# Seven block products in place of eight for three pairs of gate and up tiles, in three of four feed-forward blocks

**Profiler page.** The page is one execution under the profiler, slowest core; times in us unless marked ns, Lnnn a source line. Parts: engine busy times, 40 slices in busy tenths (PEclk is TensorE's granted clock), DMA queues, the critical chain, the costliest instruction groups (busy, mean ns, idle before and its releaser), DMA issues.

```text
span 2093.8 us, 30817 instructions
## 1 busy us (share of the span) xinstructions
PE 1901.5 (91%) x11879; PEld 1398.8 (67%) x11879; DVE 1324.0 (63%) x2207; ACT 808.7 (39%) x1287; POOL 603.5 (29%) x650
## 2 busy tenths in 40 slices
PE   6999888898777777789999998999999999989999
PEld 4997854443222222238888788888889888778887
DVE  4877796776677667556456675465457554676454
ACT  3336333222112211115445473354444544575443
POOL 1000267777777777742000004340000000020000
PEclk9999999999999999999999999999999999999999
DMA  9983599999999999987553330055555555415563
GB/s 353 353 294 94 182 350 407 409 409 409 410 409 409 409 410 407 409 340 226 182 192 127 101 101 4 25 176 185 188 175 166 182 193 181 156 63 184 182 194 106
DMA packets 255567, 510.36 MB, mean 244 GB/s; under 512 B 14810, under 2 KB 173228, under 8 KB 252380
## 3 DMA queue, kind: packets, MB, share of 16 engines
q1 hardware_dynamic: 177898, 233.95, 34.2%
q0 software_dynamic: 74416, 270.83, 32.7%
q10 hardware_dynamic: 3138, 4.00, 0.6%
HBM read 507.68 MB, written 1.05 MB: 243 GB/s over the span
## 4 chain that ended last, share of the span: by engine, by line
PE 60%; DMA 17%; POOL 8%; DVE 8%; issue 4%; ACT 3%; ACTq 0%; SPq 0%; DVEq 0%; POOLq 0%
PE bank_pair L759 23%; PE bank_pair L442 12%; PE bank_pair L793 11%; DMA hf<-in_peer_v,aux 6%; POOL big L1977 6%; DMA big<-in_peer_v,aux 5%; PE bank_pair L1849 2%; DMA aux<-in_peer_u,aux 2%; DMA big<-in_peer_u,aux 2%; PE bank_pair L2719 2%; DMA big<-in_w_mod 1%; POOL hf L1977 1%; POOL aux L1977 1%; DVE big L2095 1%; PE bank_pair L808 1%
## 5 line engine op out<-in xcount | busy, mean ns | idle before, releaser
L353 DVE TENSOR_TENSOR w_lo<-w_raw,w_hi 128x2048 fp32r<-128x2048 f32 x196 | 449.2, 2293 | 257.8 <-ACT w_hi L348 257.5
L348 ACT ACTIVATE w_hi<-w_raw 128x2048 fp32r<-128x2048 f32 x196 | 374.4, 1911 | 219.1 <-PE bank_pair L759 106.5
L1849 PE MATMUL bank_pair<-big 128*128 128x512 f32 x676 | 335.5, 620 | 93.9 <-DMA big<-in_peer_v,aux 85.4
L1849 PEld LDWEIGHTS bank_pair<-big 128*128 128x128 f32 x676 | 115.7, 190 | 291.4 <-DMA big<-in_peer_v,aux 196.8
L2095 DVE SCALAR_TENSOR_TENSOR big<-big,bank_pair 128x1024 f32<-128x1024 f32 x172 | 209.8, 1220 | 128.6 <-DMA big<-in_peer_u,aux 127.8
L759 PE MATMUL bank_pair<-w_hi,hh 128*128 128x512 f32 x704 | 277.5, 396 | 1.8 <-DVE x L1653 1.7
L759 PE MATMUL bank_pair<-w_lo,hh 128*128 128x512 f32 x704 | 273.1, 390 | 0.0
L759 PE MATMUL bank_pair<-w_hi,hl 128*128 128x512 f32 x704 | 265.6, 390 | 0.2 <-DVE hl L694 0.2
L1977 POOL DMA_INDIRECT big<-in_peer_v,aux x172 | 166.9, 970 | 67.0 <-PE bank_pair L1849 30.4
L1977 POOL DMA_INDIRECT big<-in_peer_u,aux x172 | 162.5, 945 | 74.6 <-issue 46.7
L442 PE MATMUL bank_pair<-hh,w_hi 128*128 128x256 f32 x560 | 160.7, 287 | 1.4 <-DVE w_lo L353 0.7
(11 more groups left out here) (516 smaller groups left out, 3339.2 us busy)
## 6 DMA issues: line engine op xcount, KB each, us to landing
w_raw<-in_ffn_w_in SPq DMA_DIRECT2D x176, 512.0 KB, 4.7
w_raw<-in_ffn_w_out SPq DMA_DIRECT2D x44, 1024.0 KB, 4.9
big<-in_w_mod SPq DMA_DIRECT2D x24, 1024.0 KB, 7.9
w_raw<-in_w_in SPq DMA_DIRECT2D x22, 1024.0 KB, 9.5
w_raw<-in_rwkv_w_rkv SPq DMA_DIRECT2D x12, 1024.0 KB, 5.2
w_raw<-in_peer_w_query SPq DMA_DIRECT2D x8, 1024.0 KB, 5.9
w_raw<-in_w_kv SPq DMA_DIRECT2D x8, 1024.0 KB, 5.5
w_raw<-in_w_out SPq DMA_DIRECT2D x4, 1024.0 KB, 5.1
```

The costliest lines, as they stand in the source:

```text
L348: act.activation(to, w_raw[i][:, :], ACT.Copy).then_inc(S("w_hi"), 1)
L353: dve.tensor_tensor(lo, w_raw[i][:, :], hi.bitcast(F32), ALU.subtract).then_inc(S("w_lo"), 1)
L1849: mm = pe.matmul(bank[4 + 2 * tt + half][:, :], diag[:, r % VDIAGS, :], ring_rows[turn % RROWS][:, half * 512:(half + 1) * 512], start=(r ...
```

**Timings so far.**

| what | value |
|---|---|
| time of three runs | median 2175.6 us (2167.16 to 2177.21) |
| profiled execution, from its first to its last instruction | 2093.8 us |
| TensorE busy | 1901.5 us (91% of the span) |
| VectorE busy | 1324.0 us (63%) |
| ScalarE busy | 808.7 us (39%) |
| GpSimd busy | 603.5 us (29%) |
| mean granted TensorE clock | 0.987 |
| chain that ended last | TensorE 60%, DMA 17%, GpSimd 8%, VectorE 8% |

**Computes.**

```python
def swiglu(h, w_in, w_out):
    gate, up = jnp.split(h @ w_in, 2, axis=-1)
    return (jax.nn.silu(gate) * up) @ w_out

x = x + 0.5 * swiglu(rms_norm(x, ffn_norm[l, 0]), ffn_w_in[l, 0], ffn_w_out[l, 0])
```

**Change tried.** In the feed-forward blocks 0, 1 and 3, the tiles 2 and 3, 5 and 6, 8 and 9 are taken as pairs. For such a pair the raw weights are four blocks of 128x2048: b11 and b12 are the gate and up columns for the first half of the inputs, b21 and b22 those for the second half. The result has four quarters, gate and up for each of two groups of 128 tokens. They are made from seven block products (the identity of Strassen and Winograd), three on raw weight blocks and four on sums of weight blocks (t1 to t4), with 12 matmuls each; the direct way has eight. The weight sums are made by VectorE, each as one operation on 128x2048, and each of the seven blocks is split into high and low as its own slot of the ring. Four sums of token blocks are made once for each feed-forward block and split as well. Partial sums that two quarters share leave PSUM through five additions of 128x512 by VectorE. A pair has nine slots with its two down slots, where two ordinary tiles have six. The raw blocks are loaded to four tiles outside the ring, and the loops over tiles are unrolled in these three blocks. Block 2 is as before. Left out of the diff are the loads, the semaphore counts, the arguments for bank pairs and some of ScalarE's part.

```diff
+WIDE_FFNS = (0, 1, 3)
...
+FFN_UNITS = {f: [("R", i) for i in range(FTILES)] if f not in WIDE_FFNS else
+             [("R", 0), ("R", 1), ("S", 2), ("R", 4), ("S", 5), ("R", 7), ("S", 8), ("R", 10)] for f in range(4)}
+def ffn_slots(f):
+    units, slots = FFN_UNITS[f], []
+    for at, (kind, tile) in enumerate(units):
+        before = [("o", t) for t in range(units[at - 1][1] if at else 0, tile)]
+        if kind == "R":
+            slots += [("g0", tile), ("g1", tile)] + before
+        else:
+            slots += [(step, tile) for step in ("b11", "t1", "t2", "b21", "t3")] + before + [("t4", tile), ("b22", tile)]
+    return slots + [("o", FTILES - 1)]
...
+        wide_raw = {"b11": bigs(0), "b12": bigs(1), "b21": bigs(2), "b22": bigs(3),
+                    "t1": hf[:, :, :].rearrange("p k t -> p (k t)"), "t2": bigs(0), "t3": bigs(1), "t4": bigs(2)}
...
+            def block(tile, step, b, a_hi, a_lo, start, stop):
+                n = SLOT[f, step, tile]
+                pe.wait_ge(S("w_lo"), n + 1)
+                wh, wl = (w[n % WRING][:, :].rearrange("p (k c) -> p k c", k=4) for w in (w_hi, w_lo))
+                for k in range(4):
+                    for m, (a, w) in enumerate(((a_hi, wh), (a_hi, wl), (a_lo, wh))):
+                        mm = pe.matmul(bank[b][:, :], a[:, k, :], w[:, k, :], start=(start and k == 0 and m == 0),
+                                       stop=(stop and k == 3 and m == 2), skip_group_check=True)
+                mm.then_inc(S("slot_done"), 1)
+            def of_tokens(tt, half):
+                return [a[:, 4 * half:4 * half + 4, tt * P:(tt + 1) * P] for a in (hh, hl)]
+            def of_sums(i):
+                return token_hi[:, i, :, :], token_lo[:, i, :, :]
+            def wide_products(tile):
+                w = wide_number(f, tile)
+                def summed(count):
+                    pe.wait_ge(S("ffn_sum"), EARLIER["ffn_sum"] + 5 * w + count)
+                block(tile, "b11", 0, *of_tokens(0, 0), True, False)
+                pe.wait_ge(S("token_sum"), EARLIER["token_sum"] + WIDE_FFNS.index(f) + 1)
+                block(tile, "t1", 3, *of_sums(0), True, False)
+                block(tile, "t2", 1, *of_sums(1), True, False)
+                pe.wait_ge(S("gate_copy"), EARLIER["gate_copy"] + w + 1)
+                block(tile, "b21", 0, *of_tokens(0, 1), False, True)
+                summed(1)
+                block(tile, "t3", 1, *of_sums(2), False, False)
+                n = SLOT[f, "o", tile - 1]
+                down_wait(n, tile - 1)
+                for part in range(4):
+                    mm = down(n, n % WRING, False, False, part)
+                mm.then_inc(S("slot_done"), 1)
+                summed(2)
+                block(tile, "t4", 1, *of_tokens(1, 1), False, True)
+                summed(3)
+                block(tile, "b22", 3, *of_sums(3), False, True)
+            def wide_turn(tile):
+                pe.wait_ge(S("ffn_mult"), FTILES * f + tile + 2)
+                for q in range(2):
+                    for a in range(2):
+                        for tt in range(TT):
+                            mm = pe.transpose(bank[1 + 2 * q][:, a * T + tt * P:a * T + (tt + 1) * P],
+                                              wide_up[tt][:, (2 * q + a) * P:(2 * q + a + 1) * P], ident[:, :])
+                    mm.then_inc(S("ffn_turned"), 1)
+            def wide_down(tile):
+                n = SLOT[f, "o", tile]
+                down_wait(n, tile)
+                for part in range(4):
+                    mm = down(n, n % WRING, False, False, part, tile)
+                mm.then_inc(S("slot_done"), 1)
+            def ordinary_products(tile):
+                n = SLOT[f, "g0", tile]
+                gate_up(n, 0, n % WRING, (0, 2))
+                wide_turn(tile - 2)
+                gate_up(n + 1, 1, (n + 1) % WRING, (0, 2))
+                wide_down(tile - 2)
+                wide_down(tile - 1)
+                turn_act(tile, 2)
...
+            if f in WIDE_FFNS:
+                for tile in (2, 5, 8):
+                    wide_products(tile)
+                    if tile < 8:
+                        ordinary_products(tile + 2)
+                n = SLOT[f, "g0", FTILES - 1]
+                gate_up(n, 0, n % WRING, (0, 2))
+                wide_turn(8)
+                gate_up(n + 1, 1, (n + 1) % WRING, (0, 2))
+                wide_down(8)
+                n += 1
+                down_wait(n + 2, FTILES - 2)
+                if f == 3:
+                    turn_residual(0)
+                    turn_residual(1)
...
+            if f in WIDE_FFNS:
+                act.wait_ge(S("token_sum_hi"), EARLIER["token_sum_hi"] + 2 * WIDE_FFNS.index(f) + 1)
+                act.activation(over_big[4][:, :], bigs(5), ACT.Copy).then_inc(S("token_sum_hi"), 1)
...
+                for tile in (2, 5, 8):
+                    at = SLOT[f, "b11", tile]
+                    hi.upto(at + 2)
+                    gate_copy(tile)
+                    hi.upto(at + 3)
+                    if tile > 2:
+                        act_round(tile - 1, 2)
+                    hi.upto(at + 5)
+                    wide_silu_out(tile, 0)
+                    hi.upto(at + 9)
+                    wide_silu_out(tile, 1)
+                    hi.upto(at + 10)
+                    wide_round(tile)
+                    hi.upto(at + 11)
+                    silu(tile + 2, SLOT[f, "g0", tile + 2], (0, 2))
+                    if tile < 8:
+                        hi.upto(at + 13)
...
+            def token_sums():
+                o(dve.tensor_tensor(token_flat, hh[:, :, :].rearrange("p k t -> p (k t)").bitcast(F32),
+                                    hl[:, :, :].rearrange("p k t -> p (k t)").bitcast(F32), ALU.add))
+                o.wait()
+                a11, a21, a12, a22 = (fm(token_flat)[:, 4 * half:4 * half + 4, tt * P:(tt + 1) * P]
+                                      for half in range(2) for tt in range(TT))
+                first, second, third, fourth = (token_sum[:, i, :, :] for i in range(4))
+                o(dve.tensor_tensor(first, a21, a22, ALU.add))
+                o(dve.tensor_tensor(third, a11, a21, ALU.subtract))
+                o.wait()
+                o(dve.tensor_tensor(second, first, a11, ALU.subtract))
+                o.wait()
+                o(dve.tensor_tensor(fourth, a12, second, ALU.subtract))
+                o.wait()
+                dve.sem_inc(S("token_sum_hi"), 1)
+            def token_rest():
+                dve.wait_ge(S("token_sum_hi"), EARLIER["token_sum_hi"] + 2 * WIDE_FFNS.index(f) + 2)
+                dve.tensor_tensor(over_big[7][:, :], bigs(5), over_big[4][:, :].bitcast(F32), ALU.subtract)\
+                   .then_inc(S("token_sum"), 1)
+            def wide_sum(step, tile):
+                if step == "t1":
+                    wide_landed(dve, "b11", f, tile)
+                    wide_landed(dve, "b12", f, tile)
+                    if tile > 2:
+                        dve.wait_ge(S("w_lo"), SLOT[f, "t1", tile - 3] + 1)
+                        wide_summed(dve, "t4", f, tile - 3)
+                    minuend, other = "b12", "b11"
+                elif step == "t2":
+                    wide_landed(dve, "b22", f, tile)
+                    wide_summed(dve, "t1", f, tile)
+                    dve.wait_ge(S("w_lo"), SLOT[f, "b11", tile] + 1)
+                    minuend, other = "b22", "t1"
+                elif step == "t3":
+                    wide_summed(dve, "t1", f, tile)
+                    minuend, other = "b22", "b12"
+                else:
+                    wide_landed(dve, "b21", f, tile)
+                    wide_summed(dve, "t2", f, tile)
+                    dve.wait_ge(S("w_lo"), SLOT[f, "b21", tile] + 1)
+                    minuend, other = "b21", "t2"
+                dve.tensor_tensor(wide_raw[step], wide_raw[minuend], wide_raw[other], ALU.subtract)\
+                   .then_inc(S("wide_sum"), 1)
+            def partial(tile, count):
+                home, part, b, step = ((wide_up[0], wide_silu[1], 1, "t2"), (wide_up[1], wide_silu[1], 1, "t3"),
+                                       (wide_up[1], wide_up[1], 3, "t3"), (wide_silu[1], wide_silu[1], 1, "t4"),
+                                       (wide_up[0], wide_up[0], 3, "b22"))[count - 1]
+                dve.wait_ge(S("slot_done"), SLOT[f, step, tile] + 1)
+                before = EARLIER["ffn_sum"] + 5 * wide_number(f, tile)
+                if count == 1:
+                    dve.wait_ge(S("gate_copy"), EARLIER["gate_copy"] + wide_number(f, tile) + 1)
+                if count in (3, 4):
+                    dve.wait_ge(S("ffn_sum"), before + count - 1)
+                dve.tensor_tensor(home, part, bank[b][:, :], ALU.add).then_inc(S("ffn_sum"), 1)
+            def wide_mult(tile):
+                dve.wait_ge(S("ffn_sum"), EARLIER["ffn_sum"] + 5 * wide_number(f, tile) + 5)
+                for tt in range(TT):
```

(133 more changed lines are left out.)

119 lines of the change are left out of this document (74 added, 45 removed).

**Outcome.** The kernel now needs 1.9% more time.

The changed kernel takes 2211.4 us (median of four runs, 2209.59 to 2212.95) where the kernel before takes 2171.4 us on the same chip: a ratio of 1.0191, with a 95% interval of 1.0168 to 1.0214. It is slower by 40 us.

The account below looks back on a forecast made before the run. TensorE was taken as gapless in the feed-forward stretches, with VectorE left almost no slack and stalling it: 2175.6 - 24 (saved products) + 29 (group stalls) + 20 (block starts) = 2200 us; predicted 2199 us, range 2181 to 2221.

Parts of the forecast that it names:

- The gain, 24 us for nine products fewer: Feed-forward pairs: each of nine saves one product of 12 matmuls, 2.7 us on TensorE, 24 us in all.
- The work that VectorE gains, some 20 us in a group: Three more splits, four sums, five additions and costlier multiplies bring VectorE from 24.93 to near 45 of about 50 us.
- The wait ahead of t3, 2.9 us in each of nine groups: Between the low parts of t2 and t3, VectorE has 8.25 us of work, TensorE 5.4: a stall of 2.9 us.
- The further 0.4 us that the forecast had ahead of t2: In each group, the two sums ahead of t2 cost TensorE another 0.4 us of stall.
- The block starts, 20 us of waits: Token sums, t1 and token rest delay tile 1's split: about 3.8 us stall, 2.8 at first t2; 6.6 x 3 = 20.
- a group so gives back 3.3 for 2.7 saved: Per group, stalls of 2.9 and 0.4 us against 2.7 us saved by one product; nine groups net +5 us.
- The way to the other side, 2167 us, with waits of about 1 us: Stalls of about 1 us a group, 2 a block start, through quicker VectorE sums or uncounted slack; no separate chance given.

**Why the prediction went the right way, and which step failed.**

The forecast was 2199 us, 24 us above the 2175.6 known then, with a range of 2181 to 2221. Measured were 2211.4 against 2171.4 us, 40 us. The main cause: VectorE got 60 us more work in each changed block (from 99.7 to 159.6 us in block 1), in bursts that are longer than TensorE's products beside them, and TensorE stood still, mostly for low parts. Moving one of those operations (the sum t4, behind the low parts of t3 and of the down slot that follows), with none removed, shortened the three blocks by 21.8 us, and the kernel by 17 (ratio 1.0113 in place of 1.0191); leaving out all the sums, with the order at the ends of blocks 0 and 1 changed as well, made the kernel faster than before (ratio 0.9956). In what follows a group is a pair of tiles and the ordinary tile behind it, and t1 to t4 and b21 are slots of a pair, as in the diff.

- **The gain, 24 us for nine products fewer.** It held. With all sums left out, block 1 takes 179.7 us where the kernel before takes 186.1; 3 x 2.72 us had been removed, and three waits of 0.4 to 0.5 us were left.
- **The work that VectorE gains, some 20 us in a group.** It held: 42.9 us busy in a group of 51.8, where the kernel before has 23.4 in the 47.6 us of three tiles. VectorE was not full; what mattered was the order.
- **The wait ahead of t3, 2.9 us in each of nine groups.** The mechanism was right: from the end of t2's low part to the end of t3's, VectorE has five operations where TensorE has two products. The wait measured 2.3 to 2.5 us. Part of the difference is that VectorE's large operations start 2.20 us apart in a row and not 2.29, so that the five took 8.07 us in place of 8.25, with 0.17 us of standing still among them. The Trainium skill, "VectorE: DVE Perf Modes", section on the TRN2 errata, gives a float32 tensor_tensor (N+151)/0.96 ns, which is 2291 ns for 2048 elements. The trace's 2.28 to 2.29 us agrees for a single one, and the distance in a row is shorter by 0.09 us. The further 0.4 us that the forecast had ahead of t2 did not appear in the steady groups.
- **The block starts, 20 us of waits.** Right in sum, 19.6 us, by luck, for it was shared out otherwise. The wait ahead of the turn of tile 1 (the transposes of its activations) was 5.3 and 4.9 us in blocks 1 and 3, not 3.8. Of this the token sums explain about 0.6 us, since they took 5.6 us from the first to the last in block 1 where their prices add up to 5.05; the 3.8 came without its working, so where the rest comes from stays open. In block 0 it was 7.2 us, and that was not foreseen: VectorE stood idle for 2.5 us until the second weight tile had landed. With the token sums left out, block 0 gained 0.8 us and block 1 gained 8.7. Ahead of the first t2 the wait was 0 to 1.2 us, not 2.8.
- **What failed: "a group so gives back 3.3 for 2.7 saved".** The forecast let each group lose 3.3 us in waits against the 2.7 us of its saved product, and so priced each wait by its length alone. Behind a wait the matmuls ran at 1.2 GHz for a while: about 1.6 us in six of the nine t3 products, 6.6 us at the block starts and about 3 us at two block ends, 19 us of the 43. With idle matmuls put into the waits ahead of t3, those waits stayed 2.5 us long, all nine products behind them ran at full clock, and the blocks were 8.7 us shorter. The Trainium skill, "TensorE: Matmul & The Clock Gate", Part 1, says that the clock has these two levels and follows how busy TensorE has been. The trace agrees, with starts 0.42 us apart behind a wait and 0.227 in a dense stretch.
- **A second term that was not in the sum: the ends of blocks 0 and 1.** ScalarE takes the turned activations of the last tile ahead of the last slot's high part, while VectorE has the two the other way round, so VectorE waits for ScalarE's high part and TensorE waits 2.9 us for the last activations. The change brought this in: in the kernel before VectorE takes the activations first, as ScalarE does, and the new order stands in the last two lines of the diff. Block 3 has both engines in the same order and no such wait. With its order in all three blocks, the waits were gone, and block 1 took 196.9 us in place of 202.7. With the clock behind them they are 8.9 us of the 43.4; the whole kernel moved by only 4 us (ratio 1.0172, an interval that overlaps that of the changed kernel), so the size is rough.
- **The way to the other side, 2167 us, with waits of about 1 us.** It did not come: VectorE's sums take as long as its splits, 2.28 to 2.29 us. Yet in the groups waits that short are in reach by order alone: with the sum t4 behind the low part of t3, they are 0.5 us ahead of t3 and 0.4 ahead of t4.

So the waits came out near the forecast in sum, about 49 us forecast and 47 measured, but partly by luck: 41 us of them stood where the forecast had put them, and 6 at the block ends, where it had none. The difference between the 24 us forecast and the 40 us measured is in the main the clock behind them, 19 us by the starts of the matmuls.

The two profiled executions cannot be compared by their spans, 2093.8 and 2211.0 us: 74 of the 117 us lie outside the three blocks, and the retrieval stage of the first ran at 409 GB/s, of the second at 367. The stage is the same in both kernels. The profiled executions of the six experiments, all variants of the changed kernel, ran it at 370 or 371. That the changed kernel slows it is unlikely, as the three blocks alone account for the 40 us by which the times differ, and the kernel before took 2157 to 2177 us in each of its timed executions, far above 2094. Why its one profiled execution was quicker is open.

**What to carry to other kernels.**

A saved product is worth its time only if the engine that pays for it can do so within the products beside it: add up the paying engine's operations between two results that TensorE needs, in program order, and compare with TensorE's work between the same two, rather than comparing busy shares. Where operations do not all hurry, move the one that is needed last behind those that are needed first; one such move won back about half of what was lost here (21.8 of 43.4 us in the blocks, and 17 of 41, uncertain by about 7, by the ratios of the whole kernel). Price a wait of TensorE above its own length, for the clock may fall behind it, and check the program order at a block's first and last slots apart from the steady ones.

**What the runs showed of the hardware.**

- Waits of 2.3 to 2.5 us were enough for the granted clock to fall in six of nine cases, and its place varies from execution to execution (five of nine with the same waits, where only the order at the block ends was changed). Behind waits of 0.5 us in the same place it never fell (nine of nine at 0.235 to 0.238 us a matmul with the sum t4 moved).
- Matmuls that do nothing useful kept the clock up through a wait of 2.5 us: ten of 128x256, in 2.3 us, in all nine groups.
- VectorE operations on 128x2048 float32 start 2.20 us apart in a row, though each is listed with 2.28 to 2.29 us.
- The same retrieval stage ran at 409 GB/s in the profiled execution of the kernel before, and at 367 to 371 in those of the changed kernel and its six variants.
